# A five-layer transformer on one core: a reordered delta-rule mixer, two-column modulations and a transposed feed-forward hidden layer

**Trace summary.** The page is one execution under the profiler, slowest core; times in us unless marked ns, Lnnn a source line. Parts: engine busy times, 40 slices in busy tenths (PEclk is TensorE's granted clock), DMA queues, the critical chain, the costliest instruction groups (busy, mean ns, idle before and its releaser), DMA issues. The chain is left out here.

```text
span 2063.9 us, 28352 instructions
## 1 busy us (share of the span) xinstructions
PE 1896.5 (92%) x10026; PEld 1598.3 (77%) x10026; DVE 1212.7 (59%) x1643; ACT 1067.0 (52%) x1523; POOL 86.0 (4%) x73
## 2 busy tenths in 40 slices
PE   7879988899999879989998989998989998998998
PEld 3778887778888758878877978877868886877886
DVE  5666645579989834455555755555555554445554
ACT  6434446457777725554443354445544444655443
POOL 3000000000000000010001010000010001001000
PEclk8979999889999989999998999999999999999999
DMA  9725543449989923345544545544346554334552
GB/s 344 162 105 184 175 152 112 144 151 373 371 314 371 363 74 120 107 162 184 182 153 150 188 152 185 183 150 146 113 132 208 188 183 142 103 123 153 183 184 71
DMA packets 104320, 373.55 MB, mean 181 GB/s; under 512 B 12968, under 2 KB 13552, under 8 KB 104226
## 3 DMA queue, kind: packets, MB, share of 16 engines
q1 hardware_dynamic: 101010, 362.29, 51.1%
q0 software_dynamic: 3216, 9.97, 2.1%
HBM read 369.06 MB, written 3.15 MB: 180 GB/s over the span
## 5 line engine op out<-in xcount | busy, mean ns | idle before, releaser
L678 DVE TENSOR_TENSOR s_wlo<-s_raw,s_whi 128x1024 fp32r<-128x1024 f32 x666 | 803.4, 1227 | 550.6 <-ACT s_whi L671 548.5
L671 ACT CAST s_whi<-s_raw 128x1024 fp32r<-128x1024 f32 x684 | 705.0, 1051 | 619.1 <-PE work L1251 411.3
L1251 PE MATMUL work<-s_whi,s_xth 128*128 128x512 f32 x928 | 374.8, 404 | 31.5 <-DVE s_wlo L678 15.3
L1251 PE MATMUL work<-s_whi,s_xtl 128*128 128x512 f32 x928 | 365.6, 394 | 0.0
L1251 PE MATMUL work<-s_wlo,s_xth 128*128 128x512 f32 x928 | 365.4, 394 | 0.0
L1251 PE MATMUL acc<-s_whi,s_oth 128*128 128x512 f32 x768 | 303.7, 395 | 20.1 <-DVE s_otl L1958 20.1
L1251 PE MATMUL acc<-s_whi,s_otl 128*128 128x512 f32 x768 | 302.3, 394 | 0.0
L1251 PE MATMUL acc<-s_wlo,s_oth 128*128 128x512 f32 x768 | 301.9, 393 | 0.0
L1251 PE MATMUL work<-s_xth,s_whi 128*128 128x256 f32 x800 | 235.0, 294 | 5.0 <-DVE s_xf L2353 1.8
L1251 PEld LDWEIGHTS work<-s_whi,s_xth 128*128 128x128 f32 x928 | 176.3, 190 | 78.1 <-issue 22.4
L1251 PE MATMUL work<-s_xtl,s_whi 128*128 128x256 f32 x800 | 231.6, 290 | 0.0
(11 more groups left out here) (269 smaller groups left out, 1727.4 us busy)
## 6 DMA issues: line engine op xcount, KB each, us to landing
s_raw<-in_weights SPq DMA_DIRECT2D x684, 512.0 KB, 3.9
s_gb<-in_brow POOLq DMA_DIRECT2D x12, 512.0 KB, 5.2
bias_rows<-s_arena POOLq DMA_DIRECT2D x1, 2048.0 KB, 46.5
s_h<-in_x SPq DMA_DIRECT2D x1, 1024.0 KB, 11.4
s_arena<-bias_rows POOLq DMA_DIRECT2D x2, 512.0 KB, 4.9
out<-s_h SPq DMA_DIRECT2D x2, 512.0 KB, 2.8
s_cst<-in_cst SPq DMA_DIRECT2D x1, 900.0 KB
s_arena<-bias_rows POOLq DMA_DIRECT2D x2, 256.0 KB, 3.9
```

The lines of the kernel that those rows point to most:

```text
L671: act.copy(whi[:, k % SPL, :], raw[:, k % RAW, :]).then_inc(hi_made, 1)
L678: eng.tensor_tensor(wlo[:, k % SPL, :], raw[:, k % RAW, :], whi[:, k % SPL, :].bitcast(F32), ALU.subtract)\
L1251: return pe.matmul(o, lhs, rhs, start=start, stop=stop, **kw)
```

**Old kernel.**

| | before |
|---|---|
| median of 3 runs | 2063.98 us (2061.18 to 2066.01) |
| profiled execution: time / span | 2065.54 us / 2063.9 us |
| mean granted TensorE clock | 0.957 |
| TensorE matmul busy | 1896.5 us (92%) |
| VectorE / ScalarE busy | 1212.7 us (59%) / 1067.0 us (52%) |
| GpSimd busy | 86.0 us (4%) |
| DMA | 373.55 MB, mean 181 GB/s |

**Task.**

```python
mod = (c_act @ w_mod[l] + b_mod[l])[:, None, :]          # 12 pieces of 512 columns; c is one row
sh1, sc1, g1, sh2, sc2, g2 = jnp.split(mod, 6, axis=-1)
h = rms_norm(x, norm1_w[l]) * (1.0 + sc1) + sh1
x = x + g1 * token_mixer(h, ...)
# inside the mixer, the delta rule (4 heads of 128, 2 chunks of 128 tokens):
qkv_b = silu(causal_depthwise_conv(h @ w_in[qkv], conv_w))    # 4 taps, 12 blocks of 128 channels
q, k = l2_normalize(q), l2_normalize(k)
A = eye(C) + where(strict, einsum('bhnid,bhnjd->bhnij', k * beta, k) * dec, 0)
u = triangular_solve(A, v * beta);  w = triangular_solve(A, k * beta * exp(G))
# four times:
f = jnp.square(jax.nn.relu(xn @ w_up)) @ w_down               # 1024 -> 4096 -> 1024
```

**Modification.** The eight late modulations use the two-column form of the early ones (high and low part of the vector as two stationary columns, 16 matmuls instead of 24, result in two rows of a bank of ACC); a copy to SBUF and small products with ones (`mcol`) spread the two rows over 128 partitions or turn them into columns. In the first mixer the k pieces are computed first, then q, with the decays between them; v, part of q's and v's convolution, and the modulations are placed as single pieces behind each half level of the inverse. ScalarE forms the fourth convolution tap. The inverse starts from identity minus the first level, with transposes in place of its level-0 products, and masks the next level behind the y products and not behind the x products. In the feed-forward part blocks 1 to 7 form the up product with the weights stationary and 256 tokens moving, so that the squared result is already transposed and the eight transposes of a block are left out; block 0 is as before. Squaring, rounding and the low part are done in halves of 128x512.

```diff
-    def mod(n):
-        add("mod", n, 1, 4)
-        add("modcols", n)
-
...
-    add("tblk", ("pre", 0), 1, 2)
+    rows, cols = [], []
+
+    def mods():
+        for n in cols:
+            add("mcol", n)
+        cols[:] = rows
+        for n in rows:
+            add("mrow", n)
+        rows.clear()
+
+    def block(kind, c=0):
+        if kind == "mod":
+            add("cmod", c, 0, 4)
+            rows.append(c)
+        elif kind in ("z", "va"):
+            add("nblk", (kind, 0), 2, 4)
+        else:
+            add("tblk", (kind, c), 1, 2)
+
+    block("pre", 2)
     add("bias", None, 1)
-    add("tblk", ("pre", 1), 1, 2)
+    add("conv", 2)
+    add("silu", 2)
+    block("pre", 3)
+    add("conv", 3)
+    add("silu", 3)
+    add("ba", None, 1)
+    block("pre", 0)
+    add("ntl")
+    add("dtok", 1, 2)
     add("conv", 0)
-    add("ba", None, 1)
-    for c in range(2, 6):
-        add("tblk", ("pre", c), 1, 2)
-        add("conv", c - 1)
-    add("conv", 5)
-    mod(4)
-    add("dtok", None, 6)
+    add("kscale")
+    block("pre", 1)
     add("decay", None, 1)
+    add("dtr", 1, 4)
+    add("silu", 0)
     add("decay_rows", None, 2)
-    add("dtr", None, 6)
-    add("dmat", None, 4)
-
-    fill = {0: ("nblk", ("z", 0), 2, 4), 1: ("tblk", ("qa", 0), 1, 2), 2: ("tblk", ("qa", 1), 1, 2),
-            3: ("tblk", ("ka", 0), 1, 2), 4: ("tblk", ("ka", 1), 1, 2), 5: ("tblk", ("ga", 0), 1, 2)}
+    add("kdecay")
+    block("pre", 4)
+    add("dmat", 1, 2)
+    block("pre", 5)
+    fills = [("ka", 1), ("ka", 0), ("ga", 0), ("z",), ("ga", 1), ("mod", 6), ("mod", 7), ("mod", 8), ("qa", 0),
+             ("mod", 9), ("qa", 1), ("mod", 10), ("mod", 11)]
+    ahead = {(0, "y"): [("conv", 1)], (1, "y"): [("silu", 1)], (1, "x"): [("dtok", 0, 2)], (2, "y"): [("conv", 4)],
+             (2, "x"): [("dtr", 0, 2), ("silu", 4)], (3, "y"): [("conv", 5)], (3, "x"): [("dmat", 0, 2), ("silu", 5)],
+             (4, "x"): [("dtok", 2, 2)], (5, "y"): [("vscale",)]}
     for lev in range(LEVELS):
-        add("inv_y", lev, 2)
-        mod(5 + lev)
-        add("inv_x", lev, 4 if lev < LEVELS - 1 else 2)
-        if lev in fill:
-            add(*fill[lev])
+        for kind in "yx" if lev else "y":
+            add("inv_" + kind, lev, 2 if kind == "y" or lev == LEVELS - 1 else 4)
+            mods()
+            for x in ahead.get((lev, kind), ()):
+                add(*x)
+            block(*fills.pop(0))
     add("du", None, 3)
-    add("tblk", ("ga", 1), 1, 2)
+    mods()
+    block("mod", 4)
     add("dstate", None, 2)
-    add("nblk", ("va", 0), 2, 4)
+    mods()
+    block("va")
     add("dnew", None, 1)
-    add("tblk", ("ga", 2), 1, 2)
+    mods()
     add("dout", None, 1)
+    block("mod", 5)
     add("dnorm")
-    add("tblk", ("ga", 3), 1, 2)
+    mods()
+    block("ga", 2)
+    mods()
+    block("ga", 3)
     add("dyt", None, 2)
     for g in range(HA + 1):
...
                         tile_ready(s.k + j)
                         for kc in (2 * j, 2 * j + 1):
                             for part in (whi, wlo):
                                 c0 = 512 * (kc % 2)
-                                ins = mm(ACC[0:2, a, :], C2[:, kc, :], part[:, (s.k + j) % SPL, c0:c0 + 512],
+                                ins = mm(ACC[0:2, mod_bank(a), :], C2[:, kc, :], part[:, (s.k + j) % SPL, c0:c0 + 512],
                                          kc == 0 and part is whi, kc == 7 and part is wlo)
                         ins.then_inc(used, 1)
                 elif s.name == "cols":
...
+                elif s.name == "mcol":
+                    pe.wait_ge(mod_rows, MODS.index(a) + 1)
+                    if a // 2 % 3 == 2:
+                        ins = mm(ACC[:, mod_bank(a), :], cst("one")[0:2, :], MROW)
+                    else:
+                        for c in range(4):
+                            ins = mm(ACC[:, mod_bank(a), c:c + 1], MROW[:, c * P:c * P + P], cst("one")[0:2, 0:1])
+                    ins.then_inc(mod_cols, 1)
                 elif s.name == "norm":
...
                 elif s.name == "inv_y":
-                    hear_dve()
+                    if a < 2:
+                        hear_dve()
+                    else:
+                        wait_units((x_units, x_units + 1))
                     for q in range(2):
                         begin(u + q)
                         for h in range(4):
-                            ins = mm(bank(u + q)[:, h * P:h * P + P], NTL[:, 4 * q + h, :],
-                                     XI[:, 4 * q + h, :])
+                            o, n = bank(u + q)[:, h * P:h * P + P], NTL[:, 4 * q + h, :]
+                            ins = mm(o, n, XI[:, 4 * q + h, :]) if a else tr(o, n)
                         fin(ins, u + q)
                     y_units = (u, u + 1)
                 elif s.name == "inv_x":
+                    if a > 1:
+                        wait_units((x_units + 2, x_units + 3))
                     x_units = u
...
                 elif s.name == "wout":
+                    if a == 0:
+                        pe.wait_ge(mod_used, len(MODS))
...
                 elif s.name == "ffn":
-                    def up(b, k, ub, it=None, skew=None):
-                        rows_by_cols(XT, k, ub, it=it, per=FFN_PER, skew=skew)
-
-                    def hid_tr(ub, nh, it=None):
-                        eu = 0 if it is None else it * FFN_PER["unit"]
+                    ek, eu = FFN_PER["tiles"], FFN_PER["unit"]
+
+                    def hid_tr(ub):
                         for t in range(NT):
-                            pe.wait_ge(hid_ready, (0 if it is None else it * NT) + (nh + t + 1))
-                            begin(ub + 2 + t, eu)
+                            pe.wait_ge(hid_ready, nhid + t + 1)
+                            begin(ub + t)
                             for c in range(4):
-                                ins = tr(bank(ub + 2 + t)[:, c * P:c * P + P], HID[:, t, c * P:c * P + P])
-                            fin(ins, ub + 2 + t)
...
+                                ins = tr(bank(ub + t)[:, c * P:c * P + P], HID[:, t, c * P:c * P + P])
+                            fin(ins, ub + t)
+
+                    def up(b, half, it=None):
+                        k, v = s.k + 4 + 8 * (b - 1) + 2 * half, ffn_unit(u, b, half)
+                        ik, iu = (0, 0) if it is None else (it * ek, it * eu)
+                        begin(v, iu)
+                        for m in range(2):
+                            for kc in range(KC):
+                                if m == 0 and kc % 4 == 0:
+                                    tile_ready(k + kc // 4, ik)
+                                c0 = (kc % 4) * 256 + m * P
+                                ins = mm3(bank(v)[:, m * S:m * S + S], w(k + kc // 4, c0, c0 + P),
+                                          xs_(XT, kc), kc == 0, kc == 7)
+                                if m == 1 and kc == 3:
+                                    ins.then_inc(used, 1)
+                        fin(ins, v)
+
+                    def down(b, first, last, it=None, norm=None):
+                        if b == 0:
+                            wait_units((u + 5, u + 6))
+                        else:
+                            pe.wait_ge(hid_lo, (0 if it is None else it * 4) + (nlo + 2 * b))
+                        kc = 4 * (b % 2)
+                        rows_acc(OT, range(kc, kc + 4), s.k + 8 + 8 * b if b < FBLK - 1 else s.k + s.nk - 4,
+                                 first, last, it, FFN_PER, norm=norm)
+
+                    rows_by_cols(XT, s.k, u, skew=3 + 2 * a)
+                    up(1, 0)
+                    hid_tr(u + 5)
+                    up(1, 1)
+                    down(0, True, False)
+                    with pe.Fori(0, FBLK // 2 - 1) as it:
+                        for b in (2, 3):
+                            up(b, 0, it)
+                            up(b, 1, it)
+                            down(b - 1, False, False, it)
+                    down(FBLK - 1, False, True, norm=4 + 2 * a if a < 3 else None)
+                    nhid += NT
...
+                        dve.wait_ge(d2p, n_d2p)
+                        link(dve.tensor_tensor(XTI, over(IDENT, 8), NTL, ALU.subtract))
...
+                elif s.name == "inv_y":
+                    for q in range(2):
                         full_wait(dve, u + q)
...
+                        if a == 0:
+                            free(dve.tensor_tensor(XI[:, 4 * q:4 * q + 4, :], over(IDENT, 4), v4(u + q),
+                                                   ALU.subtract), u + q)
+                    if a == 0:
+                        sync()
+                        tell_pe(level(1))
+                    elif a < LEVELS - 1:
+                        link(level(a + 1))
                 elif s.name == "inv_x":
...
+                    def square_t(b, half, it=None):
+                        done_wait(dve, ffn_unit(u, b, half), 0 if it is None else it * FFN_PER["unit"])
```

(163 more changed lines are left out.)

229 lines of the change are left out of this document (92 added, 137 removed).

**Effect.** Faster: a run takes 2.7% less time than it did.

| | before | after |
|---|---|---|
| median | 2064.99 us (2061.18 to 2067.69, 4 runs) | 2007.47 us (2005.85 to 2012.24, 4 runs) |
| ratio | | 0.9727, 95% interval 0.9703 to 0.9750 |
| profiled execution: time / span | 2065.54 us / 2063.9 us | 2005.85 us / 2004.2 us |
| mean granted clock | 0.957 | 0.966 |
| TensorE busy, matmuls recorded | 1896.5 us, 10026 | 1861.3 us, 11082 |

The change takes 57.5 us off. TensorE is busy for only 35 us less and carries out a thousand matmuls more; the other 25 us of the 59.7 us of span are time in which it stood idle. The groups of the page after show the new mix: 256-column products have doubled, the 512-column row products have halved.

What follows compares the result with a forecast made beforehand. The prediction took TensorE to bound the kernel and summed 5 (blocks) + 10 (tails) + 11 (modulations) + 2 (level 0) + 15 (first mixer) = 43 us, a little less for new VectorE waits: 2025 us, range 2000 to 2050 us.

Steps and rivals of the forecast that it cites:

- That TensorE bounds the kernel: Whole kernel: TensorE busy 1896 of 2064 us; the change is worth what leaves its stream plus first-mixer idle and slow-clock time filled.
- Idle and slow time between 80 and 160 us: First mixer: about 21 us idle plus some 9 us from slow clock; half of these 30 us to return, 15 us.
- The clock in that stretch: First mixer, 80 to 160 us: after idling, TensorE runs at 0.50 of its clock, costing some 9 us more.
- The waits inside the inverse: First mixer's inverse: left unchanged; a modulation gives 3.6 us of cover but four weight tiles VectorE needs 4.9 us to split.
- Modulations: Eight modulations: 64 fewer products at 0.227 us, 14.5 us less; spreading products cost an estimated 3 us; 11 us gained.
- Level 0 of the inverse: First level of the first mixer's inverse: loses 16 small products, 2 us gained.
- Steady feed-forward blocks: Feed-forward: 256-column products without transposes take a block from 11.7 to 11.5 us, about 5 us over 28 blocks.
- the feared way to a slower kernel: Feed-forward: 256-column products at 0.145 instead of 0.12 us cost 67 us more, about 2090 us; chance of slower 0.06.
- Tails of the feed-forward parts: Last down product of each layer no longer waits behind transposes and eviction: 2.4 us each, 10 us for four layers.
- new waits on VectorE: Place not named: a little taken off the 43 us sum, giving 2025 us.

**Why the total was right, and which terms were not.**

The main cause of the gain is cover: in the first mixer, TensorE now has independent weight products to carry out while VectorE, ScalarE and GpSimd work through the links of k's and q's chains. With the same products, but k's chain left without pieces between its links, the kernel took 2025.5 us instead of 2007.5, and with q's chain issued in one piece ahead of the inverse 2023.9 us. By the start of the router, which marks the end of the first mixer, these two are 15.2 and 10.9 us of the mixer's 36.4 us; a difference by this mark is uncertain by some 3 us, as kernels with the same first mixer differ in it by 2.3 and 3.4 us from the whole change.

- **That TensorE bounds the kernel, and that the change is worth its removed products plus the filled idle time.** Right. Of the 36 us gained ahead of the experts, 19 us are less idle time and 17 us less busy time.
- **Idle and slow time between 80 and 160 us: 30 us, half of it to come back, 15 us.** Under-sized; this is the step that missed most. The two runs without cover, k's and q's, give 26 us by the start of the router. Ahead of level 0, idle time fell from 19.9 to 4.1 us, nearly all of it and not half. A count would have shown it: four waits of the chain of 8.7, 1.5, 3.1 and 3.5 us before, and in the diff a piece of 5.8 us behind almost every link.
- **The clock in that stretch.** Right in kind. It was 0.80 up to the inverse before, 0.88 after, and 0.81 once k's chain was uncovered. The Trainium skill, TensorE: Matmul & The Clock Gate, section What's actually happening, says that "the default state is throttled, and activity releases the throttle"; these three rows agree with that.
- **The waits inside the inverse: unchanged.** Nearly right: TensorE's idle time in the inverse went from 7.2 to 5.2 us. The fear behind this was that VectorE needs 4.9 us to split a modulation's four weight tiles and the modulation covers only 3.6 us; no wait of TensorE for a weight tile stands in the inverse after the change.
- **Modulations: 14.5 us less for products, 3 us more for spreading, 11 us net.** Over-sized: 5.8 us by time and 6.6 us at the router with the old form put back. The products came out as forecast (24 in 5.6 us, 16 in 3.7 us), but each set of spreading products costs 1.0 us, eight of them 8 us and not 3; half of the sets are four products of one column each, the other half one product of 512 columns.
- **Level 0 of the inverse: 2 us.** Under-sized, as far as it can be told: 4.5 us by time, 6.3 us at the router with the products put back, but the intervals of the two kernels' ratios overlap. The products are on the chain of the inverse, with an eviction behind them; that this makes the difference is argued and not shown.
- **Steady feed-forward blocks: 5 us.** Right: a block went from 22.68 to 22.41 us, 0.27 us, about 6.5 us over 24 steady blocks. The 256-column products kept 0.12 us, so the feared way to a slower kernel did not happen.
- **Tails of the feed-forward parts: 2.4 us each, 10 us.** Under-sized, as only the wait was counted. From the last transposes to the last product's end a tail lost 0.8 us of transposes, 3.0 us of wait, and in three of the four up to 1.7 us of slow clock: 3.9 to 5.5 us, 20 us in all. The part of it that is slow clock is not fixed: with the old feed-forward part beside the new mixer the same tails had it in two of the four.
- **The heads were missing from the sum,** which took off only some 4 us for new waits on VectorE and did not say where. Block 1's product now comes right behind block 0's and asks for a weight tile that VectorE splits only after it has squared both halves of block 0; before, the transposes stood between. A wait of 3.0 us and slower products behind it cost 4.5 us at each of four heads. Splitting three tiles between the two halves took the kernel from 2007.5 to 1989.0 us. The heads of before were not free of loss either (waits of 1.0 and 0.9 us and some slow clock), so against them the new heads are 7.6 us longer in all four. The feed-forward parts thus gained 6.3 us in steady blocks and 20.4 us in the tails and gave back 7.6 us in the heads, 19 us by these two traces. Against the kernel with the old feed-forward part beside the new mixer they gained 16.0 us, so some 3 us of the 19 are clock that comes and goes. With the earlier splitting the parts are 37.5 us shorter than before the change.

So the forecast, a sum of 43 us less some 4 us for new waits, fell 18 us short of the measured 57.5 us (2025 against 2007.5 us, inside the range), and it came that near with errors that partly cancel, which is luck. In the mixer it had 28 us and the trace shows 36.4: cover was 11 us short and level 0 some 4 us, and the modulations had 4 us too much (these steps give 39 us, which is as near as the 3 us of uncertainty allow). In the feed-forward parts it had 15 us and the trace shows 18.9: the tails were 10 us short, and 7.6 us of loss at the heads had no term but the 4 us. Another 4.4 us lie in stretches behind the mixer that the change doesn't touch: they took 869.3 us before and 864.9 us after, and between 864.8 and 870.6 us in the six kernels of the experiments, so these 4.4 us are no effect that the runs show.

What stays open: how much of the cover's gain is idle time and how much is clock was not separated. How k's cover and q's place share the gain where both act was not tried, nor was the effect on the mixer of v's place or of ScalarE's share in the convolution.

**What to carry to other kernels.**

Where a chain of small products alternates with work of other engines, count for each link the wait ahead of it and the independent work that can be issued there: when a piece is longer than the wait, nearly all of the wait comes back, and with it the clock. Whenever a step between two products is removed, look at what the other engines' in-order queues did during it: here they used the time of the transposes to split the next weight tiles, and without it those tiles came late. Price very small products by what they take from the stream, not by their columns.

**What the runs showed of the hardware.**

- Small products cost far more than their columns. After the change, four one-column float32 products of a 2-row operand take 0.98 us of TensorE's stream (179.09 to 180.07 us), nearly as much as one product of 512 columns of the same type, which takes 1.05 us (224.39 to 225.44 us).
- Two stationary columns are no faster than 128: the products of 512 columns stand 0.23 us apart in both forms.
- A wait of 3 us is not always followed by the lower clock. At the tail of the first feed-forward part, 2.77 us of wait was followed by 42 products in 11.2 us before the change, at a granted clock of 0.85; with the feed-forward part of before beside the new mixer the same wait was followed by 42 products in 9.6 us, at 1.00. Each kernel has this wait at four tails: three were followed by the lower clock in the first, two in the second.
- The rate of 256-column products is within 6% of that of 512-column ones per column: 96 take 11.5 us and 48 of twice the width 10.9 us. The Trainium skill, TensorE: Matmul & The Clock Gate, section Back-to-back issue gap, gives N / 2.4 + 2.5 ns at full clock for an isolated product, by which an estimate is 109 and 216 ns, and 131 ns for 512 columns in a stream with a weight load for every product. The traces have 120 and 227 ns in such a stream, so for 512 columns they disagree with the 131 ns, and the measurement stands here.
